# A first down unit in two pieces, and another PSUM bank order for the last jobs of a phase

### What is the reference?

```python
def half_ffn(x, g, w_gu, w_down):                      # FFN_HIDDEN = 2816
    gate, up = jnp.split(rmsnorm(x, g) @ w_gu, 2, axis=-1)
    return x + 0.5 * ((jax.nn.silu(gate) * up) @ w_down)

for l in range(DEPTH):                                  # DEPTH = 2
    x = half_ffn(x, ffn1_norm[l], ffn1_w_gu[l], ffn1_w_down[l])
    x = x + concat(attention_a, attention_b, attention_c) @ w_out[l]   # of rmsnorm(x) @ w_in[l]
    x = half_ffn(x, ffn2_norm[l], ffn2_w_gu[l], ffn2_w_down[l])
y = rmsnorm(x, final_norm)
```

### What does the change do?

The first down unit of a phase is issued in two pieces, three tiles before the last pair's S3 product and five behind it. The last four of the eight down jobs, and of the eight output jobs, take the pairs of banks in the order 0, 3, 2, 1 (0, 1, 2, 3 ahead of the input projection) instead of 2, 1, 0, 3 for down and 0, 1, 2, 3 for output. `whole_pair` takes the first three tiles of A11 and A21, then the fourth of both, and likewise for A12 and A22, and the waits for `result_read` ahead of it count two jobs fewer.

```diff
+LAST_PAIRS = (0, 3, 2, 1)
+LAST_PAIRS_WIN = (0, 1, 2, 3)
+FIRST_PIECE = 3
+def down_pair(p, j):
+    if j < PAIRS:
+        return DOWN_PAIR[j]
+    return (LAST_PAIRS_WIN if p == 1 else LAST_PAIRS)[j - PAIRS]
+def down_before(p, j):
+    return DOWN_PAIR.index(down_pair(p, j))
+def out_pair(m):
+    return m if m < PAIRS else LAST_PAIRS[m - PAIRS]
...
 def first_win_jobs(l):
-    pe.wait_ge(result_read, nth(result_read, l, J_WIN - 1))
+    pe.wait_ge(result_read, nth(result_read, l, J_WIN - 2))
...
 def whole_pair(l, p, banks_of, ready):
-    for role, row, banks_at in (("A11", 0, banks_of[0:2]), ("A21", 0, banks_of[2:4]), ("A12", 1, banks_of[0:2]), ("A22", 1, banks_of[2:4])):
+    but_last, last = range(KD // 2 - 1), range(KD // 2 - 1, KD // 2)
+    for role, row, tiles in (("A11", 0, but_last), ("A21", 0, but_last), ("A11", 0, last), ("A21", 0, last),
+                             ("A12", 1, but_last), ("A22", 1, but_last), ("A12", 1, last), ("A22", 1, last)):
...
-        for k in range(KD // 2):
+        for k in tiles:
             if (role, k) == ("A21", 0):
-                pe.wait_ge(result_read, nth(result_read, l, phase_job(p, 0)))
+                pe.wait_ge(result_read, nth(result_read, l, phase_job(p, 0) - 2))
...
 def up_open(l, p):
-    pe.wait_ge(result_read, nth(result_read, l, phase_job(p, 0) - 1))
+    pe.wait_ge(result_read, nth(result_read, l, phase_job(p, 0) - 3))
...
         whole_pair(l, p, WHOLE_BANKS, lambda k: tile_count(norm, k))
+        pe.wait_ge(result_read, nth(result_read, l, phase_job(p, 0)))
         sum_of_squares(l, norm)
...
 def up_begin(l, p):
-    pe.wait_ge(result_read, nth(result_read, l, phase_job(p, 0) - 1))
+    pe.wait_ge(result_read, nth(result_read, l, phase_job(p, 0) - 3))
     p1(l, p, 0)
     p5(l, p, 0)
-    pe.wait_ge(result_read, nth(result_read, l, phase_job(p, 0)))
+    pe.wait_ge(result_read, nth(result_read, l, phase_job(p, 0) - 2))
     p2(l, p, 0)
     p3(l, p, 0)
     p6(l, p, 0)
+    pe.wait_ge(result_read, nth(result_read, l, phase_job(p, 0)))
...
 def down_unit(l, p, u, piece=None):
+    first, last_k = (k0, k1) if piece is None else (k0, k0 + FIRST_PIECE) if piece == 0 else (k0 + FIRST_PIECE, k1)
...
+    for k in range(first, last_k):
+        done = tile_products(down_pair(p, j), ("down", p, u), k - k0, h_hi[:, k, :], h_lo[:, k, :], k == 0, k == PAIR_N - 1)
+    if piece != 0:
+        done.then_inc(chunk_used, 1)
...
 up_cycle(l, p, PAIR_N - 2)
+down_unit(l, p, 0, 0)
 p7(l, p, PAIR_N - 1)
-down_unit(l, p, 0)
+down_unit(l, p, 0, 1)
 p4(l, p, PAIR_N - 1)
...
 def output_job(l, m):
     if m >= PAIRS:
-        pe.wait_ge(result_read, nth(result_read, l, J_OUT + m + 1 - PAIRS))
+        pe.wait_ge(result_read, nth(result_read, l, J_OUT + out_pair(m) + 1))
```

More of the change, by code:

```diff
@@ L1494, in down @@
                     dve.wait_ge(chunk_used, nth(chunk_used, l, USED_AT[("down", p, u)] + 1))
-                    product = pair(DOWN_PAIR[j % PAIRS])
+                    product = pair(down_pair(p, j))
                     nc.vector.scalar_tensor_tensor(product, product, 0.5, halves(rstd[:, :]), ALU.mult, ALU.mult).then_inc(down_scaled, 1)
@@ L1669, in _ @@
                         dve.wait_ge(output_done, nth(output_done, l, j // 2 + 1))
-                    nc.vector.scalar_tensor_tensor(halves(x[:, m, :]), pair(j), 1.0, halves(x[:, m, :]), ALU.mult, ALU.add).then_inc(result_read, 1)
+                    nc.vector.scalar_tensor_tensor(halves(x[:, m, :]), pair(out_pair(j)), 1.0, halves(x[:, m, :]), ALU.mult, ALU.add).then_inc(result_read, 1)
                     dve.wait_ge(result_read, nth(result_read, l, J_OUT + j + 1))
@@ L1807, in whole_pair @@
             def whole_pair(l, p, banks_of, ready):
-                for role, row, banks_at in (("A11", 0, banks_of[0:2]), ("A21", 0, banks_of[2:4]), ("A12", 1, banks_of[0:2]), ("A22", 1, banks_of[2:4])):
+                but_last, last = range(KD // 2 - 1), range(KD // 2 - 1, KD // 2)
+                for role, row, tiles in (("A11", 0, but_last), ("A21", 0, but_last), ("A11", 0, last), ("A21", 0, last),
+                                         ("A12", 1, but_last), ("A22", 1, but_last), ("A12", 1, last), ("A22", 1, last)):
                     unit = ("up", p, 0, role)
+                    banks_at = banks_of[0:2] if role[1] == "1" else banks_of[2:4]
                     made(l, unit)
                     unit_hi, unit_lo, _ = weights(unit)
-                    for k in range(KD // 2):
+                    for k in tiles:
                         tile = row * (KD // 2) + k
@@ L1823, in whole_pair @@
                                           skip_group_check=True)
-                    done.then_inc(chunk_used, 1)
+                    if tiles == last:
+                        done.then_inc(chunk_used, 1)
             def sum_of_squares(l, norm):
@@ L1882, in up_cycle, with down_unit @@
                 p6(l, p, n + 1, i)
-            def down_unit(l, p, u):
+            def down_unit(l, p, u, piece=None):
                 j, part = DOWN_ORDER[u]
                 last = pair_index(p, PAIR_N - 1)
-                if part == 0:
+                if part == 0 and piece != 1:
                     if j >= PAIRS:
-                        pe.wait_ge(result_read, nth(result_read, l, phase_job(p, j - PAIRS) + 1))
+                        pe.wait_ge(result_read, nth(result_read, l, phase_job(p, down_before(p, j)) + 1))
                     elif j == 0 and p % PHASES == 0:
@@ L1900, in down_unit @@
                     pe.wait_ge(parked_set, nth(parked_set, l, p // PHASES + 1))
+                first, last_k = (k0, k1) if piece is None else (k0, k0 + FIRST_PIECE) if piece == 0 else (k0 + FIRST_PIECE, k1)
                 if j < 2:
[L1902 to L1905, removed]
+                    pe.wait_ge(h_set, nth(h_set, l, max(pair_index(p, n) for n in range(PAIR_N) if first <= tile_of(p, n) < last_k) + 1))
+                for k in range(first, last_k):
+                    done = tile_products(down_pair(p, j), ("down", p, u), k - k0, h_hi[:, k, :], h_lo[:, k, :], k == 0, k == PAIR_N - 1)
+                if piece != 0:
+                    done.then_inc(chunk_used, 1)
             def ffn(l, which):
@@ L2008, in output_job @@
                     if m == 0:
-                        tile_products(m, unit, f, xg_hi[:, k, :], xg_lo[:, k, :], f == 0, f == KD // 2 - 1, (0,))
+                        tile_products(out_pair(m), unit, f, xg_hi[:, k, :], xg_lo[:, k, :], f == 0, f == KD // 2 - 1, (0,))
                 if m == 0:
@@ L2013, in output_job @@
                     k = KD // 2 + f
-                    done = tile_products(m, unit, (m % 2) * (KD // 2) + f, xg_hi[:, k, :], xg_lo[:, k, :], f == 0, f == KD // 2 - 1,
+                    done = tile_products(out_pair(m), unit, (m % 2) * (KD // 2) + f, xg_hi[:, k, :], xg_lo[:, k, :], f == 0, f == KD // 2 - 1,
                                          (1,) if m == 0 else (0, 1))
```

### What did one profiled run look like?

How to read it: one execution, slowest core, us unless ns; L and a number is a source line. 1 busy time by engine, 2 the same in 40 slices (tenths; PEclk the granted TensorE clock), 3 DMA queues, 4 the chain that set the end, 5 groups by cost and what they waited for, 6 DMA issues and landing times. The chain is left out here.

```text
span 2097.7 us, 42560 instructions
## 1 busy us (share of the span) xinstructions
PE 2032.7 (97%) x15834; PEld 1938.5 (92%) x15834; DVE 1471.2 (70%) x2559; ACT 976.0 (47%) x2046; POOL 570.2 (27%) x473
## 2 busy tenths in 40 slices
PE   7999999999999999999999999999999989999997
PEld 7999999997679899999989999999966789999997
DVE  7974995454766995697789659855456579838963
ACT  6551553324654653354455335533245455515542
POOL 2320440212332440331144024213033333203411
PEclk9999999999999999999999999999999999999998
DMA  3333224432001224233323423335310012332241
GB/s 139 101 132 110 97 97 149 156 133 88 1 21 39 93 100 151 71 100 138 104 80 101 150 72 101 139 112 201 109 37 3 30 41 101 131 121 91 100 141 63
DMA packets 58869, 206.88 MB, mean 99 GB/s; under 512 B 6808, under 2 KB 8728, under 8 KB 58200
## 3 DMA queue, kind: packets, MB, share of 16 engines
q1 hardware_dynamic: 51840, 186.80, 26.2%
q10 hardware_dynamic: 6884, 18.10, 2.3%
HBM read 198.06 MB, written 7.41 MB: 98 GB/s over the span
## 5 line engine op out<-in xcount | busy, mean ns | idle before, releaser
L1235 DVE SCALAR_TENSOR_TENSOR w_lo<-raw,w_hi 128x512 fp32r<-128x512 f32 (+2 forms) x306 | 336.0, 1102 | 183.3 <-ACT w_hi L696 182.8
L696 ACT ACTIVATE w_hi<-raw 128x512 fp32r<-128x512 f32 (+2 forms) x306 | 222.8, 733 | 292.5 <-PE banks L1717 257.4
L1161 POOL TENSOR_TENSOR w_sum<-raw 128x512 f32<-128x512 f32 x84 | 120.0, 1428 | 668.1 <-PE banks L1741 334.7
L1741 PE MATMUL banks<-xg_hi,w_hi 128*128 128x272 f32 x1008 | 291.8, 289 | 8.7 <-DVE w_lo L1235 4.0
L1741 PE MATMUL banks<-xg_hi,w_lo 128*128 128x272 f32 x1008 | 291.8, 289 | 0.0
L1741 PE MATMUL banks<-xg_lo,w_hi 128*128 128x272 f32 x1008 | 290.4, 288 | 0.0
L1741 PE MATMUL banks<-t_hi,v_hi 128*128 128x272 f32 x672 | 195.5, 291 | 10.3 <-ACT u L746 6.4
L1741 PEld LDWEIGHTS banks<-xg_hi,w_hi 128*128 128x128 f32 x1008 | 189.7, 188 | 11.6 <-DVE w_lo L1235 6.7
L1741 PE MATMUL banks<-t_hi,w_hi 128*128 128x272 f32 x672 | 194.3, 289 | 1.7 <-DVE t_lo L1264 1.5
L1741 PE MATMUL banks<-t_hi,w_lo 128*128 128x272 f32 x672 | 194.6, 290 | 0.0
L1741 PE MATMUL banks<-t_hi,v_lo 128*128 128x272 f32 x672 | 193.8, 288 | 0.0
(11 more groups left out here) (233 smaller groups left out, 5344.5 us busy)
## 6 DMA issues: line engine op xcount, KB each, us to landing
raw<-w_stream SPq DMA_DIRECT2D x352, 512.0 KB, 3.8
mla_quv<-w_mla ACTq DMA_DIRECT2D x2, 2048.0 KB, 13.0
bias<-bias_in ACTq DMA_DIRECT2D x2, 1698.5 KB, 8.0
x<-x_in ACTq DMA_DIRECT2D x4, 272.0 KB, 6.8
x<-x_in SPq DMA_DIRECT2D x4, 272.0 KB, 7.4
av_out<-vt ACTq DMA_DIRECT2D x2, 544.0 KB, 3.1
ak_out<-ak ACTq DMA_DIRECT2D x2, 544.0 KB, 4.7
ckv_out<-ckv ACTq DMA_DIRECT2D x2, 544.0 KB, 3.4
```

The lines of the kernel that those rows point to most:

```text
L696: nc.scalar.activation(hi, from_, ACT.Copy).then_inc(hi_split, 1)
L1161: done = nc.gpsimd.tensor_tensor(total, a21, a22, ALU.add)
L1235: nc.vector.scalar_tensor_tensor(lo, from_, 1.0, hi.bitcast(f32), ALU.mult, ALU.subtract).then_inc(lo_split, 1)
L1741: done = mm(banks[:, bank, 0:HALF], w[:, wk], v[k], start=fresh and k == 0 and step == 0, stop=k == KD // 2 - 1 and step == 2, skip_group_ ...
```

### How long did it take before?

| | before |
|---|---|
| time, median of 3 | 2098.17 us |
| profiled execution, its own time | 2099.46 us |
| its span | 2097.7 us |
| TensorE (PE) busy | 2032.7 us, 97%, 15834 matmuls |
| VectorE (DVE) busy | 1471.2 us, 70% |
| ScalarE (ACT) busy | 976.0 us, 47% |
| GpSimd (POOL) busy | 570.2 us, 27% |
| mean granted TensorE clock | 0.995 |

### What did the forecast say?

The prediction took TensorE, busy 97% of the span, to bound the kernel. It summed 4.2 us (split) + 3.7 us (layer boundary) - 0.3 us (clock) = 7.6 us saved, giving 2090.6 us, range 2087.5 to 2094.5.

### What happened to the run time?

The edit hardly moved the run time (-0.41%).

The changed kernel took 2089.93 us (median of 6, 2089.54 to 2091.17) against 2098.15 us before (median of 6): 8.2 us less, a ratio of 0.9959 with a 95% interval of 0.9949 to 0.9969. The span of the profiled execution fell from 2097.7 to 2088.0 us, which is 1.5 us more than the times.

What follows compares the result with a forecast made beforehand.

Steps and rivals of the forecast that it cites:

- The split takes away eight waits for the copy, 4.2 us: Between the last pair's S2 and S3 products: about eight TensorE waits of 0.53 us for ScalarE's copy go, 4.2 us.
- The new order saves 4.5 us at the layer boundary: Layer boundary: a 3.0 us wait and about 1.5 us lost to a low clock go; 3.7 us of 4.5 kept.
- twelve tile products ahead of tile 7: Layer boundary: once reordered, TensorE has twelve tile products of work before it needs tile 7.
- At the second FFN's opening almost nothing comes back: Ahead of the second FFN: the 4.5 us of output-result waits mostly stay lost, as TensorE already waits for A12's low part.
- The single wait of nearly 3 us may lower the clock: Before A12 in the second FFN: idle gathered in one piece may lower TensorE's clock; 0.3 us charged for both layers.
- Nothing else waits through the new banks: Reordering of banks: no other wait should arise, since each reused pair was read a job earlier.
- The way to slower: Phase ends: down work waiting for the last pair's hidden tile would cost 14 us, giving 2109 us; chance of slower 0.04.

### Why was the prediction right, and which of its terms were not?

The time was forecast at 2090.6 us and measured at 2089.93 us, 8.2 us below the kernel before. **The main cause is the split of the first down unit**: it fills TensorE's wait for ScalarE's copy between the S2 and S3 products at the end of each of the eight phases, and with the split alone the eight phases add up to 1429.7 us instead of 1435.6. The rest is the layer boundary, 17.6 us before and 15.0 us with the new order alone.

- *The split takes away eight waits for the copy, 4.2 us.* The mechanism was right: 12 such waits became 4. The term was too small. The prediction took the listed idle time, 0.53 us as the mean of all 12; the eight that went had 3.9 us listed, and the gain was 0.74 us for most phases, 5.7 us in all. The list counts from the modelled end of the last matmul, 0.29 us behind its start, though the next would have started 0.125 us behind it; and the second matmul after a wait came 0.23 us behind the first. With one tile instead of three in the first piece the same waits were gone, and seven of the eight phases were as short.
- *The new order saves 4.5 us at the layer boundary, of which 3.7 us stay, since ScalarE's parking and square root then come last.* The waits of 3.0 us and the stretch at a clock of 0.52 did go. But 2.6 us stayed, and what came last was not ScalarE: it was VectorE's low part of the next pair's A11, for which TensorE now waits 2.07 us. A21's weights come free earlier, so GpSimd's weight sums start earlier and run beside VectorE's token sums, two of which took 1.42 and 1.43 us instead of 0.44 and 0.50. With GpSimd held back there they took 0.44 and 0.50 again and the wait fell to 0.62 us; only then did ScalarE's parking come last, with a wait of 1.68 us, and the stretch up to the end of that phase was 0.75 us longer. The engine named in the prediction was the second limit, not the first. The prediction also counted twelve tile products ahead of tile 7, the last x tile; in the changed kernel there are 14 (10.5 us, from 1045.88 to 1056.38), and neither count limits, as that tile's low part was ready at 1053.87.
- *At the second FFN's opening almost nothing comes back, since A12's low part sets the end.* Right: with the old order put back there alone the two stages lasted 292.94 and 292.73 us, against 292.93 and 292.70 us with the new one. The 4.5 us of waits for the output results only moved to stand ahead of A12.
- *The single wait of nearly 3 us may lower the clock; 0.3 us charged.* Not needed. In layer 0 the clock fell in both kernels, after a wait of 2.38 us before and 3.13 us afterwards, and the stage was as long; in layer 1 it fell in neither. With one tile in the first piece it did not fall in layer 0 after 3.14 us, and the stage lasted 292.93 us all the same: TensorE then waited 1.21 us behind the whole pair for a low part of weights, a wait that the changed kernel, slower there, did not have.
- *Nothing else waits through the new banks.* Right: the down, output and up products have no new wait for a reused pair of banks in the list.
- *The way to slower, down work waiting for the last pair's hidden tile because S3 comes later:* it did not happen. No wait for a hidden tile appears, and each phase is shorter.

That the sum came out within 0.7 us of the time is partly luck: 1.5 us too little for the split and 0.3 us charged for a clock that cost nothing stand against 1.1 us too much for the boundary.

### What carries over to other kernels?

A short wait of TensorE cost more here than its listed idle time: take start to start of the matmuls around it, less the usual step, here 0.75 us for a listed 0.49. A wait that goes is only worth what the next wait in the chain leaves: before pricing it, find when every input of the following products is ready on the other engines, as the 4.5 us at the second FFN's opening, worth nothing, show. When buffers come free earlier, ask which engine starts earlier and whom it then runs beside.

### What did the runs show of the hardware?

Two VectorE operations with both inputs in SBUF, 0.44 and 0.50 us alone, took 1.42 and 1.43 us while GpSimd added tiles in SBUF; each ended 0.3 us after the GpSimd operation that ran when it began. The Trainium skill, "SBUF — State Buffer", section "SBUF: two separate sides", says that of such a VectorE operation and a GpSimd operation that reads SBUF the one that starts first locks a shared pair of ports for its whole instruction, and the other is held up. The trace agrees: 1.12 and 1.14 us were left of GpSimd's 1.49 and 1.30 us when the VectorE operations began, and with GpSimd's sums held back the same two took 0.44 and 0.50 us again.

TensorE's clock fell to the lower of its two levels after waits of 2.06 to 3.14 us, but not each time: after 2.06 us at the layer boundary in the kernel with one tile in the first piece (0.63 in the next 3 us), and not after 2.07 us at the same place in the changed kernel (1.00); after 3.13 us at the second FFN's opening of layer 0 in the changed kernel, and not after 3.14 us there in the kernel with that one tile. It cost 1.25 us behind the layer boundary and 1.5 us inside the attention, as much as a term of this sum, but nothing at the second FFN's opening of layer 0, where a later wait of 1.2 us for VectorE went in its place.
